# Gates and branch projections of two blocks with the tokens on the output rows

**Trace summary.** One profiled execution on the slowest core, in us unless ns is written; L12 is line 12 of the kernel. 1 busy time (PEld: TensorE's weight loads), 2 busy tenths in 40 slices (PEclk: granted clock), 3 DMA queues, 4 the chain that ended last, 5 costly groups with the idle time before them and its releaser, 6 DMA issues.

```text
span 814.4 us, 14360 instructions
## 1 busy us (share of the span) xinstructions
PE 803.4 (99%) x5992; PEld 762.4 (94%) x5992; DVE 627.0 (77%) x916; ACT 438.3 (54%) x597; POOL 33.2 (4%) x32
## 2 busy tenths in 40 slices
PE   7899999999999999999999999999999999999998
PEld 7899799999999999999888999999999999999998
DVE  5998999887898997676977686644787776777765
ACT  7838577627546445444866546654336544545351
POOL 1000000000000000000000000000000121111210
PEclk9999999999999999999999999999999999999999
DMA  8997757974536865555454544444444655455501
GB/s 350 425 420 267 275 192 289 365 277 146 217 113 253 309 261 204 204 169 196 156 174 142 202 162 149 149 145 173 156 146 168 228 206 186 162 204 203 175 33 52
DMA packets 25487, 168.99 MB, mean 208 GB/s; under 512 B 2896, under 2 KB 3408, under 8 KB 5840
## 3 DMA queue, kind: packets, MB, share of 16 engines
q1 hardware_dynamic: 25280, 168.08, 56.0%
q10 hardware_dynamic: 144, 0.01, 0.0%
HBM read 167.03 MB, written 1.05 MB: 206 GB/s over the span
## 4 chain that ended last, share of the span: by engine, by line
PE 84%; DVE 10%; DMA 3%; ACT 2%; issue 1%; SPq 0%; DVEq 0%; ACTq 0%
PE ps L1645 57%; PE ps L1676 13%; PE ps L1679 7%; DVE wlo L993 4%; PE ps L1718 3%; DMA raw<-in_w_in 2%; ACT whi L471 1%; PE ps L1900 1%; PE ps L1871 1%; PE ps L1872 1%; DVE probs L1178 1%; DMA raw<-in_first_unit 1%; DVE raw L969 1%; PE ps L1933 1%; DVE small L1183 0%
## 5 line engine op out<-in xcount | busy, mean ns | idle before, releaser
L993 DVE TENSOR_TENSOR wlo<-raw,whi 128x2048 fp32r<-128x2048 f32 (+1 forms) x130 | 291.4, 2247 | 85.4 <-ACT whi L471 82.3
L471 ACT ACTIVATE whi<-raw 128x2048 fp32r<-128x2048 f32 (+2 forms) x139 | 250.6, 1810 | 104.8 <-PE ps L1679 67.5
L1645 PE MATMUL ps<-h_two,whi 128*128 128x256 f32 x1328 | 245.1, 286 | 2.2 <-DVE wlo L993 2.1
L1645 PEld LDWEIGHTS ps<-h_two,whi 128*128 128x128 f32 x1328 | 208.2, 193 | 4.9 <-DVE wlo L993 2.3
L1645 PE MATMUL ps<-h_two,wlo 128*128 128x256 f32 x664 | 188.7, 284 | 0.0
L1645 PEld LDWEIGHTS ps<-h_two,wlo 128*128 128x128 f32 x664 | 128.0, 193 | 0.0
L1645 PE MATMUL ps<-flo,whi 128*128 128x256 f32 x352 | 99.7, 283 | 0.0
L1645 PE MATMUL ps<-fhi,whi 128*128 128x256 f32 x352 | 99.7, 283 | 0.0
L1645 PE MATMUL ps<-fhi,wlo 128*128 128x256 f32 x352 | 99.7, 283 | 0.0
L1645 PEld LDWEIGHTS ps<-fhi,whi 128*128 128x128 f32 x352 | 67.6, 192 | 0.0
L1645 PEld LDWEIGHTS ps<-flo,whi 128*128 128x128 f32 x352 | 67.6, 192 | 0.0
(11 more groups left out here) (258 smaller groups left out, 1345.4 us busy)
## 6 DMA issues: line engine op xcount, KB each, us to landing
raw<-in_w_up SPq DMA_DIRECT2D x44, 1024.0 KB, 4.8
raw<-in_w_in SPq DMA_DIRECT2D x43, 1024.0 KB, 4.8
raw<-in_w_down SPq DMA_DIRECT2D x22, 1024.0 KB, 4.8
raw<-in_w_ada SPq DMA_DIRECT2D x14, 1024.0 KB, 5.3
raw<-in_branches SPq DMA_DIRECT2D x10, 1024.0 KB, 4.9
raw<-in_w_out SPq DMA_DIRECT2D x4, 1024.0 KB, 7.4
raw<-in_w_o SPq DMA_DIRECT2D x4, 1024.0 KB, 4.9
raw<-in_w_mem_kv SPq DMA_DIRECT2D x3, 1024.0 KB, 8.8
```

The source lines that it names most:

```text
L471: return nc.scalar.activation(dst, src, func, **kw)
L993: V.tensor_tensor(wlo[:, w % SPLIT, c:UNIT], raw[:, slot, c:UNIT], f32(whi[:, w % SPLIT, c:UNIT]), ALU.subtract).then_inc(raw_done, 1)
L1645: ins = mm(out_, l, r, start=start and i == 0, stop=stop and i == 2, **kw)
```

**Starting point.**

| What | Value |
|---|---|
| median of 3 runs | 815.6 us (814.95 to 816.28) |
| the profiled execution | 816.16 us, span 814.4 us |
| granted TensorE clock, mean | 0.998 |
| TensorE matmuls | 803.4 us, 99% of the span |
| TensorE weight loads | 762.4 us, 94% |
| VectorE | 627.0 us, 77% |
| ScalarE | 438.3 us, 54% |
| data moved | 168.99 MB, mean 208 GB/s |

**Task.**

```
# block 1
ga, gd = the last 2048 columns of h @ w_in
merged = sigmoid(ga) * (out_a @ w_branch_swa) + sigmoid(gd) * (out_d @ w_branch_diff)
x = x + gate1 * (merged @ w_out)
# block 2
g1, g2, g3 = the last 3072 columns of h @ w_in
merged = (sigmoid(g1 + bg1) * (y_conv @ w_br_conv) + sigmoid(g2 + bg2) * (y_moba @ w_br_moba)
          + sigmoid(g3 + bg3) * (y_mem @ w_br_mem))
x = x + merged @ w_o
```

**Modification.** The gates of both blocks and all branch units take the tall form. The weights are laid out for it on the host. The eight gate units of block 1 and the twelve of block 2 become ten pairs. `gate_rows` and `mg_rows` hold tokens on the rows, so the gated sum is formed with tokens on the rows. It has to be turned before the projection: `turn_merged` has eight transposes of 128 x 128 for each half of 512 channels, four calls in all, and ScalarE and VectorE then read the turned half out of PSUM. The bias of block 2 is now a row. It is copied to all 128 rows in memory (`gate_bias`, 1.5 MB for 3072 channels) and loaded by two DMAs ahead of the load of WIN2+21. VectorE adds it while it empties the banks, at the head of every second step from 16 on, and ScalarE then takes tanh in place, behind its rounding. The pairs use two of the banks 0 to 2 in turn, and TensorE's wait for the second bank stands in the middle of a pair's first unit, ahead of its `tt` 1. In the projection, the first two units go over the first half of the contraction before both go over the second half, with the second call of `turn_merged` between the first two pieces.

```
-TALL = {WIN1 + 7: (0, 1), WIN2: (0, 1), WIN2 + 2: (2, 7), WIN2 + 4: (0, 1), WIN2 + 6: (2, 7)}
+TALL = {WIN1 + 7: (0, 1), WIN1 + 9: (2, 0), WIN1 + 11: (1, 2), WIN1 + 13: (0, 1), WIN1 + 15: (2, 0),
+        WIN2: (0, 1), WIN2 + 2: (2, 7), WIN2 + 4: (0, 1), WIN2 + 6: (2, 7),
+        WIN2 + 14: (1, 2), WIN2 + 16: (0, 1), WIN2 + 18: (2, 0), WIN2 + 20: (1, 2), WIN2 + 22: (0, 1), WIN2 + 24: (2, 0)}
...
+MERGED_BANKS = (((2, 3), (2, 3)), ((6, 7), (2, 3)))
...
+                if (kind, n) == ("w", WIN2 + 21):
+                    sp.wait_ge(emptied["dve"], EVACUATED[WIN2 + 13][1])
+                    sp.dma_start(gate_bias[:, :], t["gate_bias"][:, 0:2 * D]).then_inc(sem("memt_landed"), 16)
+                    sp.dma_start(last_bias[:, :], t["gate_bias"][:, 2 * D:3 * D]).then_inc(sem("memt_landed"), 16)
...
-                        empty(w, gate[:, 2 * (k - 9):2 * (k - 9) + 2, :], pair(bank), ACT.Tanh, scale=0.5)
+                        for tt in range(NT):
+                            empty(w, gate_pair((k - 9) // 2)[:, tt], ps[:, unit_banks(w)[tt], :], ACT.Tanh, scale=0.5)
...
+            def round_merged(k, half):
+                act.wait_ge(sem("mg_turned"), 2 * k + half + 1)
                 for i in range(2):
-                    copy(hhi[:, c:c + 2, :], mg[:, c:c + 2, :], scale=0.5).then_inc(sem("mghi_ready"), 1)
+                    copy(hhi[:, c:c + 2, :], pair(ps[:, MERGED_BANKS[k][half][i], :]), scale=0.5)\
+                        .then_inc(sem("mghi_ready"), 1)
...
+                if s >= 16 and s % 2 == 0:
+                    for tt in range(NT):
+                        rows = gate_pair((s - 16) // 2)[:, tt]
+                        act.wait_ge(emptied["dve"], EVACUATED[WIN2 + s - 2 + tt][1])
+                        ins = copy(rows, rows, ACT.Tanh, scale=0.5)
...
+                if s >= 16 and s % 2 == 0:
+                    dve.wait_ge(gemm_done, WIN2 + s)
+                    dve.wait_ge(sem("memt_landed"), 48)
+                    for tt in range(NT):
+                        V.tensor_tensor(gate_pair(p)[:, tt], ps[:, unit_banks(WIN2 + s - 1)[tt], :], bias, ALU.add)\
+                            .then_inc(emptied["dve"], 1)
...
             def tall(w, h, tts=(0, 1), ready=None, last=False):
...
                     for tt in tts:
+                        if tt == 1 and k == 0 and w in TALL:
+                            wait_for_banks(w + 1)
...
             def branch(w, tile0, waits, last=False):
-                for i in range(4):
-                    channels(w, i, 512, yhi[:, tile0:tile0 + 4, :], ylo[:, tile0:tile0 + 4, :], 4, last=i == 3,
-                             signal=sem("first_bank_done") if last and i == 1 else None)
+                for tt in range(NT):
+                    for kt in range(4):
+                        y = slice(P * tt, P * tt + P)
+                        ins = three(ps[:, unit_banks(w)[tt], :], wt(whi, w, kt, 0, 512, 512), wt(wlo, w, kt, 0, 512, 512),
+                                    yhi[:, tile0 + kt, y], ylo[:, tile0 + kt, y], kt == 0, kt == 3, weights_move=True)
...
+            def turn_merged(k, half):
+                for tt in range(NT):
+                    pe.wait_ge(sem("merged"), 4 * k + (tt + 3 if half else 2))
+                    for c in range(4):
+                        at = S * (c % 2) + P * tt
+                        ins = nc.tensor.transpose(ps[:, MERGED_BANKS[k][half][c // 2], at:at + P],
+                                                  mg_rows[:, tt, 512 * half + P * c:512 * half + P * c + P], ident[:, :])
+                ins.then_inc(sem("mg_turned"), 1)
...
             def project_merged(o0, k):
+                half_contraction(o0, k, 0)
+                turn_merged(k, 1)
+                half_contraction(o0 + 1, k, 0)
+                half_contraction(o0, k, 1)
+                half_contraction(o0 + 1, k, 1)
+                for u in range(2, 4):
...
             for u in range(4):
                 branch(BR1 + u, ...)
+                if u == 2:
+                    turn_merged(0, 0)
...
             for u in range(6):
                 branch(BR2 + u, ...)
+                if u == 3:
+                    turn_merged(1, 0)
```

More of the change, by code:

```diff
@@ L179, in build_evacuations @@
         on_dve = (BR1 <= w < FFN1 or BR2 <= w < FFN2
-                  or WIN2 <= w < BR2 and IN2[w - WIN2][0] in ("cx", "cb"))
+                  or WIN2 <= w < BR2 and IN2[w - WIN2][0] in ("cx", "cb", "g"))
         e = "x1" if WO1 <= w < FFN1 else "x5" if WO2 <= w < FFN2 else "dve" if on_dve else "act"
@@ L183, in build_evacuations @@
         done[w] = (e, counts[e])
-        if w in TALL_FIRST and w not in TALL:
-            before[w], last_in[unit_banks(w)[1]] = set(), w
+        if w in TALL_FIRST:
+            b = unit_banks(w)[w - TALL_FIRST[w]]
+            before[w], last_in[b] = {last_in[b]} if b in last_in else set(), w
             continue
@@ L900, in _ @@
                         empty(w, conv_c[:, c:c + 2, :], pair(bank))
[L901 to L905, removed]
                 if s == 4:
@@ L1287, in merge @@
                         dve.wait_ge(gemm_done, w + 1)
-                    c = 4 * half + 2 * i
-                    g = gate[:, KT * r + c:KT * r + c + 2, :]
+                    g = gate_pair(2 * r + half)[:, i]
+                    total = mg_rows[:, i, 512 * half:512 * half + 512]
                     if r == 0:
-                        ins = V.scalar_tensor_tensor(out=mg[:, c:c + 2, :], in0=g, scalar=1.0, in1=pair(ps[:, bank, :]),
+                        ins = V.scalar_tensor_tensor(out=total, in0=g, scalar=1.0, in1=ps[:, bank, :],
                                                      op0=ALU.add, op1=ALU.mult)
@@ L1295, in merge @@
                     else:
-                        term = pair(probs[:, i, 0:512])
-                        ins = V.scalar_tensor_tensor(out=term, in0=g, scalar=1.0, in1=pair(ps[:, bank, :]),
+                        term = probs[:, i, 0:512]
+                        ins = V.scalar_tensor_tensor(out=term, in0=g, scalar=1.0, in1=ps[:, bank, :],
                                                      op0=ALU.add, op1=ALU.mult)
@@ L1303, in merge @@
                             link(ins)
-                        ins = V.tensor_tensor(mg[:, c:c + 2, :], mg[:, c:c + 2, :], term, ALU.add)
+                        ins = V.tensor_tensor(total, total, term, ALU.add)
                         if r == nbr - 1:
@@ L1314, in low_merged @@
                     c = slice(4 * half + 2 * i, 4 * half + 2 * i + 2)
-                    V.scalar_tensor_tensor(out=hlo[:, c, :], in0=mg[:, c, :], scalar=0.5, in1=f32(hhi[:, c, :]),
-                                           op0=ALU.mult, op1=ALU.subtract).then_inc(sem("mglo_ready"), 1)
+                    V.scalar_tensor_tensor(out=hlo[:, c, :], in0=pair(ps[:, MERGED_BANKS[k][half][i], :]), scalar=0.5,
+                                           in1=f32(hhi[:, c, :]), op0=ALU.mult, op1=ALU.subtract)\
+                        .then_inc(sem("mglo_ready"), 1)
             def merge_all(b0, nbr, o0, k):
+                if k:
+                    dve.wait_ge(sem("gates_made"), 6)
+                else:
+                    dve.wait_ge(emptied["act"], EVACUATED[WIN1 + 16][1])
                 for u in range(1, 2 * nbr):
                     merge(b0 + u - 1, u - 1, nbr, k)
-                    if u % nbr == 0:
+                    if u == nbr + 1:
                         low_merged(k, 0)
@@ L1997, in branch @@
                     pe.wait_ge(s_, n)
-                for i in range(4):
-                    channels(w, i, 512, yhi[:, tile0:tile0 + 4, :], ylo[:, tile0:tile0 + 4, :], 4, last=i == 3,
-                             signal=sem("first_bank_done") if last and i == 1 else None)
-            def project_merged(o0, k):
-                for u in range(4):
+                for tt in range(NT):
[3 more added lines that the diff above has]
+                                    yhi[:, tile0 + kt, y], ylo[:, tile0 + kt, y], kt == 0, kt == 3, weights_move=True)
+                    if last and tt == 0:
+                        ins.then_inc(sem("first_bank_done"), 1)
@@ new lines, in half_contraction @@
+            def half_contraction(w, k, half):
+                if half == 0:
+                    begin(w)
+                for kt in range(4 * half, 4 * half + 4):
+                    if kt % 2 == 0:
+                        pe.wait_ge(sem("mglo_ready"), 4 * k + kt // 2 + 1)
+                    for i in range(2):
+                        ins = three(ps[:, unit_banks(w)[0], S * i:S * i + S], wt(whi, w, kt, P * i, P, 256),
+                                    wt(wlo, w, kt, P * i, P, 256), hhi[:, kt, :], hlo[:, kt, :], kt == 0 and i == 0,
+                                    kt == KT - 1, skip_group_check=True)
+                if half:
+                    ins.then_inc(gemm_done, 1)
@@ L2189 @@
         "w_in_2": np.concatenate([tall_units(a["w_in_2"], [c for _, c in IN2[0:8:2]]),
[L2190 removed]
```

(3 more changed lines are left out.)

42 lines of the change are left out of this document (23 added, 19 removed), and 2 rows, old and new, of the table VECTORS.

**After the run.** The kernel needs nearly the same time, 0.46% more.

The changed kernel takes 819.75 us (median of five runs, 818.12 to 820.28), the kernel before 815.13 (814.58 to 816.28) beside it: ratio 1.0046, interval 1.0036 to 1.0057. It is slower, by half a per cent. The forecast was 818.1, in a range of 813.9 to 821.2.

What follows compares the result with a forecast made beforehand. The prediction took TensorE's issue time as the bound (99% busy). Its terms, -9.6 + 3.7 + 0.5 + 2.0 + 4.5 + 1.4, summed to +2.5 us: median 818.1 us, range 813.9 to 821.2.

Steps and rivals of the forecast that it cites:

- Form of the units: Gate and branch units of both blocks: 30 units, each 5.44 us in place of 5.76, -9.6 us.
- Turns: Merged sum ahead of the projection: four calls of eight transposes, 0.93 us each, none waiting, +3.7 us.
- Gain lost in WIN1+9 and +10: Block 1 gates: transposes' weight loads wait for VectorE, so TensorE's saving just before is given back, +0.5 us.
- Branch starts: First branch unit of each block: TensorE waits until the last gate pair's bank 2 is emptied, together +2.0 us.
- Second banks: Block 2 gates, steps 15 to 21: TensorE waits for VectorE's add, queued behind the attention item, +4.5 us.
- The norm: Behind WO1, block 1: second turn delays ScalarE's rounding, so FFN1's sums of squares wait, +1.4 us, bounds 0 and 2.5.
- At nothing: Twelve adds, tanh calls behind the rounding, and the 1.5 MB bias load: hidden, 0 us, upper bound 3 us.
- (a): Rival, block 2 gates: banks free in time, no second-bank waits, total -2.0 us, 813.6 us; chance 0.13.
- (b): Rival, after the 1.7 us pause in step 16: clock falls, 1.7 us lost, 819.8 us; chance 0.19.
- (c): Rival, norm behind WO1: its chain is absorbed, that term about 0, 816.7 us, no change; chance 0.14.
- (d): Rival, step 16: bias load lands late, up to 3 us once, 820 us; chance 0.06.

Runs made afterwards that it cites:

- e4: Changed kernel with earlier bias adds, other banks for the first branch units, and weight rounding ahead of the second turned half; 811.53 us, ratio 0.9951 to the kernel before.
- e5: Changed kernel with each of the 32 transposes of the merged sum written twice into the same place; 823.11 us, ratio 1.0089 to the kernel before.
- e2: Changed kernel with each block's first branch unit writing free banks 6 and 7 in place of bank 2; 817.7 us, ratio 1.0026 to the kernel before.
- e1: Changed kernel with VectorE's bias adds in block 2's steps 15 to 21 moved ahead of the division, not heading the next step; 815.65 us, ratio 0.9999 to before.
- e3: Changed kernel with weights of projection units 3 and 4 rounded and subtracted ahead of the second turned half; 817.37 us, ratio 1.0024 to the kernel before.
- e6: Changed kernel with the 24 gate bias columns put back, unused, into the load of the vectors; 819.86 us, ratio 1.0055 to the kernel before.

**Why the prediction was right.**

The forecast was 818.1. The median is 1.6 us higher. Of that, 0.9 is in the sum (3.4 between the profiles, 3.3 and 3.7 by levels, against 2.5); the rest is which clock levels the few runs drew. By its own steps:

1. *Form of the units.* Right in size where nothing breaks the row. From 158.28 to 172.56 us in BR1 are 21 products in 14.28 us, 0.2267 us a matmul, and 5.44 a unit; the last branch unit, behind the first turn, took 174.26 to 179.80, 5.54 with the restart. Where attention's small matmuls break a unit, the gain is less: the unit from 116.96 took 5.84 us before, the one from 115.75 took 5.56 after. That is 0.28 in place of 0.32, and around two of the breaks the halves gained 0.09 and 0.12 in place of 0.16. From 115.45 to 157.04 TensorE took 0.73 us less than before, where 6.5 units of 0.32 less a start of 1.08 give 1.00: the breaks took 0.27. By the rule of the Trainium skill ("TensorE: Matmul & The Clock Gate", Back-to-back issue gap) that the prediction weighed, 30 units would have gained an estimated 1.8 us (5.24 - 5.18 = 0.06 each; the prediction wrote 1.9) and the kernel been 10.3 us slower. The traces disagree with it: 0.120 us in place of 0.109 at 256 columns and 0.2267 in place of 0.216 at 512, and e4, which has only this gain and the turns, is 3.7 to 4.4 faster than before.
2. *Turns.* Right: 0.79 for eight, and with the dearer first product behind them 175.04 - 173.47 - 0.68 = 0.89 and 183.91 - 182.67 - 0.36 = 0.88. Four make 3.5, forecast 3.7. None waits, and e5 shows that none is hidden.
3. *Gain lost in WIN1+9 and +10.* Right: TensorE reached this point 0.48 us earlier by its own work and waited the more: at 115.45 the weight loads had waited 1.00 us, before 0.55.
4. *Branch starts.* Right: 157.04 - 150.45 = 6.59 for a unit of 5.44; 0.07 of the 1.15 was there before (158.97 - 153.14 = 5.83 for 5.76), so 1.08, forecast 0.95. In block 2 the last gate unit took 568.03 - 561.60 = 6.43, so 0.99, forecast 1.05. e2 gives 1.8 for both.
5. *Second banks.* Right in place, number and order of size. The two halves behind the scores took 7.23, 6.63, 6.26 and 6.25 us where 5.53 would do: 1.7, 1.1, 0.7, 0.7, together 4.25, forecast 4.5. With restarts and breaks it is more: from the end of the scores of step 15 to that of the last item's values, 492.15 to 553.20, the stretch grew by 2.29 us, though its eight units should have saved 2.56, so 4.85 in all. e1 gives 3.5 to 4.2.
6. *The norm.* Right: the first unit of FFN1, without its clock or weights touched, took 211.71 - 203.69 = 8.02 us against 211.86 - 205.05 = 6.81 before, +1.2; forecast 1.4. The path is the forecast one: ScalarE's rounding of the next weights began at 184.71, 4.9 us after WO1 began at 179.80 (forecast 5.0, before 2.3). e3 gives 0.9 to 1.3, and its trace 1.2.
7. *At nothing.* Right: the two parts of the bias were issued at 490.4 and 490.8 and landed 5.1 and 6.0 us later, so at 495.5 and 496.8. The first add began at 498.64, and no wait names the bias.

```profile
gate_bias<-in_gate_bias SPq DMA_DIRECT2D x1, 1024.0 KB, 5.1
last_bias<-in_gate_bias SPq DMA_DIRECT2D x1, 512.0 KB, 6.0
```

8. *The start*, which the sum did not have: +0.3 in the profile.

The rivals: (a) the banks were not free in time; e1 is the kernel that makes them so. Level by level it is 0.2 and 0.5 below the kernel before, not 2.0: 0.8 to 1.2 of this is what the whole sum had too low, and the banks gave back 3.5 to 4.2 in place of 4.5. (b) The clock stayed at 1.00 in the windows behind the pause of step 16 (length, busy by engine, clock, DMA share, GB/s):

```profile
490.00:550.00 60.00, 56.75 (x280) 44.51 (x279) 38.54 (x61) 33.70 (x61) 0.00 (x0) 1.00 0.47 171
550.00:566.00 16.00, 16.00 (x72) 13.25 (x72) 8.66 (x6) 7.45 (x7) 0.00 (x0) 1.00 0.50 181
```

(c) needs the wait at the sums of squares to be absent; it is there. (d) needs a wait for the bias, and there is none.

The term that was off by most is the first: it took 0.32 from unbroken rows for all 30 units, though the attention items break many of the gate units, and so it had the gain too high by 0.27 in block 1 and about 0.6 in block 2 (4.85 - 4.25 in step 5, restarts and breaks together). The start (+0.3) was not in the sum at all. That the total is off by only 0.9 is in part luck, as smaller errors go the other way: the turns, the second banks, the norm and the start of BR2 were priced 0.7 us too high together, the start of BR1 0.1 too low. This makes 0.6 of the 0.9; no row shows where the other 0.3 is. No experiment puts a single stage back into its old form, so the gain of the form stands on the spacing in the traces and on e4.

**What to carry over.**

A cheaper form of the matmuls is worth its gain per unit only until the banks come free: write down for each bank who empties it, and what stands ahead of that in the engine's queue. Here about 7.5 us of a gain forecast at 9.6 (8.0 to 8.7 by e4, an estimate: its gain with the turns, step 3 and the start added back) went into three orders and bank choices that a few lines put right, while the turns (3.5 us) are a price that stays in this form. Look first at what an emptying operation is queued behind, not at how long it takes.

**What the runs showed of the hardware.**

*The clock at the start differs from execution to execution.* TensorE pauses for 2.1 us (before) or 2.5 us (all others), until 40.3 to 41.3 us. In some executions the granted clock then falls for about four microseconds. Before it did: a mixture of its two levels, 1.2 and 2.4 GHz. The window of e6:

```profile
41.00:45.00 4.00, 4.00 (x23) 4.00 (x23) 4.00 (x5) 1.64 (x1) 0.00 (x0) 0.59 0.99 402
```

The same windows of the changed kernel, whose pause was as long:

```profile
38.00:41.00 3.00, 0.48 (x4) 0.41 (x4) 2.75 (x3) 2.88 (x5) 0.00 (x0) 1.00 1.02 423
41.00:45.00 4.00, 4.00 (x36) 4.00 (x36) 4.00 (x4) 1.87 (x1) 0.00 (x0) 1.00 1.00 406
```

It did 36 matmuls there where e6 did 23. All five profiled executions with a mean clock of 0.998 (before, e1, e2, e5, e6) have 0.57 to 0.66 in this window, the three with 1.000 (changed, e3, e4) have 1.00. The runs at 0.998 are 1.0 to 2.0 us longer in the mean than those at 1.000, in every kernel, the one before too. A median of five runs moves by that much with the draw, which is why e3 looked twice as good as it is. What decides it in one execution or another, no run shows. The pause of 1.5 us at 499 us was followed by no such fall in the five profiles that have it (changed, e2, e3, e5, e6); there is one profile of each.

*Writing the same transposes again costs more than the first time* (0.87 us for eight against 0.79). No run tells why.
